# A delta rule on raw feature-major q and k, its products regrouped around the levels of the inverse, and other ends of the projections

## The diff under test

- The convolution stage stores q and k feature-major as they leave the SiLU, stores k and v token-major, and ScalarE takes the sums of squares of the turned q and k rows. Its loops are unrolled.
- The lengths of q and k are no longer applied to q and k. They are folded into the diagonal matrices at the inverse's start, into v and into the epsilon of the output's norm; these small tables are made beside the gate projection, which also applies the gate's SiLU.
- The cumulated decays come back from DRAM as broadcast rows, are cut by an added mask on GpSimd and go through the exponential on ScalarE.
- The delta rule subtracts the state's part from v ahead of the inverse, so neither U nor W is made; all its products but those of the levels are cut into two groups of four heads and issued between the levels.
- In the output projections the residual sums wait for their own tile, and two of the last four norms go to ScalarE and GpSimd.

The waits of the new delta rule functions and some helpers are left out.

```diff
--- before.py
+++ after.py
...
+        def beside(t):
+            return t > HALF_T and t % 2 == 1
+        def wait_finished(eng, t):
+            if beside(t):
+                eng.wait_ge(finished[1], (t - HALF_T) // 2 + 1)
+            else:
+                eng.wait_ge(finished[0], t + 1 if t <= HALF_T else HALF_T + (t - HALF_T) // 2 + 1)
...
+            def norm_beside(t):
+                act.wait_ge(nmr_done, (t - HALF_T) // 2 + 1)
+                act.activation(y[:, t], y[:, t], ACT.Identity, bias=shift[:, (t - HALF_T) // 2], scale=rstd[:, t]).then_inc(normed, 1)
+            if hi is None:
+                norm_beside(HALF_T + 1)
+                norm_beside(HALF_T + 3)
+            else:
                 for t in range(TT):
+                    if t in (2, 4):
+                        norm_beside(HALF_T + t - 1)
                     act.wait_ge(turned, t + 1)
                     act.copy(hi[:, :, t * P:(t + 1) * P], turned_ps(t)).then_inc(hi_copied, 1)
...
+                    if last and t < HALF_T - 1:
+                        mm.then_inc(tile_done, 1)
...
+                hf = t // HALF_T
+                if t % HALF_T < HALF_T - 1:
+                    dve.wait_ge(tile_done, (HALF_T - 1) * hf + t % HALF_T + 1)
+                else:
+                    dve.wait_ge(step_done, 2 + k_tiles * (hf + 1))
...
-            dve.wait_ge(step_done, 2 + 2 * k_tiles)
             add_resid(HALF_T)
             for t in range(HALF_T, TT):
                 if t + 1 < TT:
                     add_resid(t + 1)
                 tile_moments(t)
-            for t in range(HALF_T, TT):
+            for t in range(HALF_T, TT, 2):
                 centre(t)
                 turned_lo(t - HALF_T)
                 finish(t)
+                turned_lo(t - HALF_T + 1)
...
+                if beside(t):
+                    pool.wait_ge(rstd_ready, 2 * t + 2)
+                    pool.tensor_tensor(shift[:, (t - HALF_T) // 2], mean_var[:, t, 0:1], rstd[:, t], ALU.mult).then_inc(shifted, 1)
+                    pool.wait_ge(shifted, (t - HALF_T) // 2 + 1)
+                    pool.tensor_scalar(shift[:, (t - HALF_T) // 2], shift[:, (t - HALF_T) // 2], -1.0, None, ALU.mult
+                                       ).then_inc(nmr_done, 1)
+            pool.wait_ge(affine_in, 32)
+            for t in (HALF_T + 1, HALF_T + 3):
+                i = (t - HALF_T) // 2
+                pool.wait_ge(normed, i + 1)
+                pool.tensor_tensor(y[:, t], y[:, t], gain_b[:], ALU.mult).then_inc(scaled, 1)
+                pool.wait_ge(scaled, i + 1)
+                pool.tensor_tensor(y[:, t], y[:, t], bias_b[:], ALU.add).then_inc(finished[1], 1)
...
+            def square_rows(j):
+                for t in range(TT):
+                    act.activation(squares[:, t], turn[:, j % 2, t], ACT.Square, accum_out=sumsq[:, t, j:j + 1]
+                                   ).then_inc(squared, 1)
+                act.wait_ge(squared, TT * (j + 1))
+            def copy_out(j):
+                s, i = j % 2, j - Q
+                act.wait_ge(stored[s], 16 * (i // 2))
+                act.copy(rows[:, s], turn[:, s]).then_inc(copied, 1)
+                act.wait_ge(copied, i + 1)
+                act.dma_start(out[:, :, i * P:(i + 1) * P].rearrange("t p n -> p t n"), rows[:, s]).then_inc(stored[s], 16)
...
+                act.activation(conv[:, s], acc[:, s], ACT.Copy, scale=tap(j, GDN_CONV - 1)).then_inc(tap_done, 1)
+                if j + 2 < n_tiles:
+                    split_hi(j + 2)
+                act.wait_ge(acc_free, j + 1)
+                act.activation(conv[:, s], conv[:, s], ACT.Silu).then_inc(silu_done, 1)
                 act.wait_ge(turned, j + 1)
+                if j < QK:
+                    square_rows(j)
+                if j >= Q:
+                    copy_out(j)
...
+    def lengths(pool):
+        pool.memset(half[:], 0.5).then_inc(len_step, 1)
+        pool.tensor_scalar(k_len[:], k_sumsq, 1e-6, None, ALU.add).then_inc(len_step, 1)
...
+        pool.tensor_tensor(k_len[:], k_len[:], half[:], ALU.pow).then_inc(len_step, 1)
+        pool.tensor_scalar(q_eps[:], q_sumsq, GDN_DK * EPS, GDN_DK * 1e-6 * EPS, ALU.mult, ALU.add).then_inc(len_step, 1)
...
+        pool.tensor_tensor(cc[:], c[:], c_next[:], ALU.mult).then_inc(len_step, 1)
...
+            def kk(m, q):
...
+                for h in in_group(q):
+                    mm = pe.matmul(c_ps[q][:, h % HG], x_t[:, m % 2, H + h], x_t[:, m % 2, H + h], start=True, stop=True)
+                mm.then_inc(kk_done, 1)
+            def qk(m, q):
...
+                for h in in_group(q):
+                    mm = pe.matmul(d4_ps[q][:, h % HG], x_t[:, m % 2, H + h], x_t[:, m % 2, h], start=True, stop=True)
+                mm.then_inc(qk_done, 1)
...
+            def k_state(n, q):
...
+                for h in in_group(q):
+                    mm = pe.matmul(c_ps[q][:, h % HG], k_et[:, h], state[:, n % 2, h], start=True, stop=True)
+                mm.then_inc(ks_done, 1)
+            def outputs(n, q):
+                s = n % 2
...
+                for h in in_group(q):
+                    pe.matmul(d4_ps[q][:, h % HG], q_et[:, s, h], state[:, s, h], start=True, stop=False)
+                    mm = pe.matmul(d4_ps[q][:, h % HG], attn[:, s, h], v_new[:, h], start=False, stop=True)
+                mm.then_inc(o_done, 1)
+            def new_values(n, q):
...
+                for h in in_group(q):
+                    mm = pe.matmul(v_ps[q][:, h % HG], xt[:, h], u[:, h], start=True, stop=True)
+                mm.then_inc(v_done, 1)
...
+            def key_values(n, q):
...
+                for h in in_group(q):
+                    mm = pe.matmul(d4_ps[q][:, h % HG], k_d[:, n % 2, h], v_new[:, h], start=True, stop=True)
+                mm.then_inc(kv_done, 1)
...
+            first_x(0)
+            for n in range(TT):
+                more = n + 1 < TT
+                for l in range(1, LEVELS + 1):
+                    for q in range(2):
+                        products_b(n, l, q)
+                    if l == 1:
+                        k_state(n, 0)
+                    if l == 2 and n > 0:
+                        outputs(n - 1, 0)
+                    if l == 3 and more:
+                        kk(n + 1, 0)
+                    if l == 4 and more:
+                        qk(n + 1, 0)
+                    for q in range(2):
+                        products_x(n, l, q)
+                    if l == 1:
+                        k_state(n, 1)
+                    if l == 2 and n > 0:
+                        outputs(n - 1, 1)
+                    if l == 3 and more:
+                        kk(n + 1, 1)
+                    if l == 4 and more:
+                        qk(n + 1, 1)
                 for q in range(2):
+                    new_values(n, q)
+                if more:
+                    first_x(n + 1)
...
+                    turn_out(n - 1)
                 for q in range(2):
+                    key_values(n, q)
+            for q in range(2):
+                outputs(TT - 1, q)
+            turn_out(TT - 1)
...
+            def decays(m):
+                s = m % 2
+                act.wait_ge(gc_in[s], 16 * (m // 2) + 16)
+                act.wait_ge(decay_cut, m + 1)
+                for h in range(H):
+                    act.activation(decay[:, h], decay[:, h], ACT.Exp, bias=neg_gc[:, m, h:h + 1]).then_inc(decay_exp, 1)
...
+                    act.wait_ge(k_et_done, m)
+                    act.wait_ge(q_et_done, m)
+                act.activation(exp_row[:], gc_row[:, s], ACT.Exp).then_inc(exp_row_done, 1)
...
+            def decayed_keys(m, q):
+                dve.wait_ge(kk_done, 2 * m + q + 1)
+                dve.wait_ge(decay_exp, H * (m + 1))
...
+                    dve.wait_ge(t_done, LV * (m - 1))
+                dve.tensor_tensor(group(b_mat[:, m % 2], q), c_ps[q], group(decay, q), ALU.mult).then_inc(b_done, 1)
+            def start(m):
+                s = m % 2
+                dve.wait_ge(b_done, 2 * m + 2)
+                dve.wait_ge(diag_done, 2 * m + 2)
...
+                    dve.wait_ge(xt_placed, 2 * (m - 1))
+                for half in (low, high):
+                    dve.tensor_tensor(xt_blk[half, s], b_mat[half, s, :, half], first_c[half], ALU.mult).then_inc(first_done, 1)
+                dve.wait_ge(first_done, 2 * m + 2)
+                dve.tensor_tensor(xt_blk[:, s], xt_blk[:, s], unit_c[:], ALU.add).then_inc(start_done, 1)
+            def decayed_queries(m, q):
+                dve.wait_ge(qk_done, 2 * m + q + 1)
...
+                    dve.wait_ge(o_done, 2 * (m - 1))
+                dve.tensor_tensor(group(attn[:, m % 2], q), d4_ps[q], group(decay, q), ALU.mult).then_inc(attn_done, 1)
...
+            def rests(n, q):
+                dve.wait_ge(ks_done, 2 * n + q + 1)
+                dve.wait_ge(v_s_done, n + 1)
...
+                    dve.wait_ge(v_done, 2 * n)
```

(205 more changed lines are left out.)

727 lines of the change are left out of this document (298 added, 429 removed).

## The program it belongs to

```python
def _odd_mixer(x, w_in, conv_w, a_log, dt_bias, norm_w, w_out):
    hproj = x @ w_in
    qkv = jax.nn.silu(_causal_dwconv(hproj[..., :3 * GDN_W], conv_w))
    gate = hproj[..., 3 * GDN_W:4 * GDN_W]
    ...
    q = _l2norm(_heads(qkv[..., :GDN_W], GDN_HEADS).astype(F32)) * (GDN_DK ** -0.5)
    k = _l2norm(_heads(qkv[..., GDN_W:2 * GDN_W], GDN_HEADS).astype(F32))
    v = _heads(qkv[..., 2 * GDN_W:], GDN_HEADS).astype(F32)
    ...
    o = _rms(_gated_delta_rule(q, k, v, beta, g)) * norm_w.astype(F32)
    o = (_merge(o) * jax.nn.silu(gate.astype(F32))).astype(x.dtype)
    return o @ w_out

def _gated_delta_rule(q, k, v, beta, g):
    ...
    diff = gc[..., :, None] - gc[..., None, :]
    decay = jnp.where(tri, jnp.exp(jnp.where(tri, diff, 0.0)), 0.0)
    kb = k * beta[..., None]
    a_mat = jnp.eye(c, dtype=F32) + jnp.where(strict, jnp.einsum('bhnid,bhnjd->bhnij', kb, k) * decay, 0.0)
    rhs = jnp.concatenate([v * beta[..., None], kb * jnp.exp(gc)[..., None]], -1)
    sol = lax.linalg.triangular_solve(a_mat, rhs, left_side=True, lower=True, unit_diagonal=True)
    u, w = sol[..., :dv], sol[..., dv:]
    attn = jnp.where(tri, jnp.einsum('bhnid,bhnjd->bhnij', q, k) * decay, 0.0)
    ...
    def step(state, inp):
        qd_n, u_n, w_n, attn_n, kd_n, gl_n = inp
        v_new = u_n - jnp.einsum('bhcd,bhde->bhce', w_n, state)
        o_n = jnp.einsum('bhcd,bhde->bhce', qd_n, state) + jnp.einsum('bhij,bhje->bhie', attn_n, v_new)
        state = state * jnp.exp(gl_n)[..., None, None] + jnp.einsum('bhcd,bhce->bhde', kd_n, v_new)
        return state, o_n
```

## The kernel as it stood

| what | value |
|---|---|
| time, median of three runs | 3397.13 us |
| time of the profiled execution | 3395.88 us |
| its span in the profile | 3394.1 us |
| PE, DVE, ACT, POOL busy, share of the span | 90%, 42%, 29%, 9% |
| convolution stage's first weight load | 1640.8 us |
| gate stage's first load | 1946.2 us |
| delta rule's first load | 2060.8 us |
| output projection's first load | 2496.2 us |
| TensorE busy from 2300 to 2350 us | 42.58 of 50 us, granted clock 0.97 |
| VectorE busy from 2300 to 2350 us | 31.01 of 50 us |
| GpSimd busy from 2300 to 2350 us | 16.60 of 50 us |

### One profiled run, no edit

One profiled execution on the slowest core, in us unless ns is written; L12 is line 12 of the kernel. 1 busy time (PEld: TensorE's weight loads), 2 busy tenths in 40 slices (PEclk: granted clock), 3 DMA queues, 4 the chain that ended last, 5 costly groups with the idle time before them and its releaser, 6 DMA issues. The chain is left out here.

```text
span 3394.1 us, 47099 instructions
## 1 busy us (share of the span) xinstructions
PE 3065.0 (90%) x18740; PEld 2583.5 (76%) x18740; DVE 1442.1 (42%) x2152; ACT 1000.2 (29%) x1276; POOL 315.3 (9%) x316
## 2 busy tenths in 40 slices
PE   8999888988799999899799796888876999998997
PEld 6888677867688888788588675877865788887885
DVE  4111055836444333353544324666537334433354
ACT  3112146722223322222233222433322222221221
POOL 0000083311000000000000003323201000000000
PEclk9999998989899999999899898999988999999998
DMA  4222242342211110423222222011032111111322
GB/s 151 99 99 99 79 172 72 112 149 87 88 42 45 49 49 25 161 93 105 81 93 87 72 75 88 27 52 52 8 125 100 62 49 40 46 49 65 133 93 105
DMA packets 119076, 278.10 MB, mean 82 GB/s; under 512 B 33456, under 2 KB 59184, under 8 KB 108464
## 3 DMA queue, kind: packets, MB, share of 16 engines
q1 hardware_dynamic: 80656, 234.50, 20.0%
q10 hardware_dynamic: 38304, 41.95, 3.6%
HBM read 219.66 MB, written 56.75 MB: 81 GB/s over the span
## 5 line engine op out<-in xcount | busy, mean ns | idle before, releaser
L301 PE MATMUL ffn_up_acc<-ffn_x_hi,ffn_up_w_hi 128*128 128x512 f32 x1408 | 435.6, 391 | 26.6 <-DVE ffn_up_w_lo L339 26.6
L301 PE MATMUL ffn_up_acc<-ffn_x_lo,ffn_up_w_hi 128*128 128x512 f32 x1408 | 434.9, 390 | 0.0
L301 PE MATMUL ffn_up_acc<-ffn_x_hi,ffn_up_w_lo 128*128 128x512 f32 x1408 | 434.3, 390 | 0.0
L345 DVE SCALAR_TENSOR_TENSOR ffn_up_conv<-ffn_up_acc,ffn_up_taps,ffn_up_conv 128x1023 f32<-128x1023 f32 x88 | 112.9, 1283 | 565.9 <-ACT ffn_up_conv L317 565.9
L301 PEld LDWEIGHTS ffn_up_acc<-ffn_x_hi,ffn_up_w_hi 128*128 128x128 f32 x1408 | 265.1, 188 | 82.5 <-issue 27.4
L317 ACT ACTIVATE ffn_up_conv<-ffn_up_acc,ffn_up_taps 128x1024 f32<-128x1024 f32 x88 | 106.3, 1208 | 704.4 <-PE ffn_up_acc L301 704.4
L301 PEld LDWEIGHTS ffn_up_acc<-ffn_x_lo,ffn_up_w_hi 128*128 128x128 f32 x1408 | 265.4, 188 | 55.4
L301 PEld LDWEIGHTS ffn_up_acc<-ffn_x_hi,ffn_up_w_lo 128*128 128x128 f32 x1408 | 265.0, 188 | 55.2
L467 PE MATMUL ffn_down_acc<-ffn_down_w_hi,ffn_down_a_hi 128*128 128x512 f32 x704 | 219.1, 393 | 26.6 <-DVE ffn_down_w_lo L503 23.8
L235 PE MATMUL even_in_acc<-even_in_w_hi,even_x_hi 128*128 128x512 f32 x576 | 225.2, 391 | 14.2 <-DVE even_x_lo L198 14.2
L236 PE MATMUL even_in_acc<-even_in_w_lo,even_x_hi 128*128 128x512 f32 x576 | 225.0, 391 | 0.0
(11 more groups left out here) (348 smaller groups left out, 5530.2 us busy)
## 6 DMA issues: line engine op xcount, KB each, us to landing
ffn_up_w_raw<-in_ffn_up SPq DMA_DIRECT2D x44, 1024.0 KB, 4.8
ffn_down_w_raw<-in_ffn_down SPq DMA_DIRECT2D x88, 512.0 KB, 3.4
even_in_w_raw<-in_ev_w_in SPq DMA_DIRECT2D x18, 1024.0 KB, 6.5
hp<-even_in_stage ACTq DMA_DIRECT2D x18, 1024.0 KB, 4.2
even_out_w_raw<-in_ev_w_out SPq DMA_DIRECT2D x24, 512.0 KB, 3.4
odd_qkv_w_raw<-in_od_w_qkv SPq DMA_DIRECT2D x24, 512.0 KB, 3.4
qkv<-odd_qkv_rows ACTq DMA_DIRECT2D x24, 512.0 KB, 3.2
gdn_x<-qkv SPq DMA_DIRECT2D x8, 1536.0 KB, 8.3
```

What stands on the lines that cost most here:

```text
L301: mm = pe.matmul(acc[:, s, g, tok], ww[:, s, g, k], xx[:, k, tok], start=(k == 0 and ww is w_hi and xx is xhi), stop=(k == KD - 1 and ww i ...
L345: dve.scalar_tensor_tensor(out=c[:, 1:SEQ], in0=acc[:, s, g, 0:SEQ - 1], scalar=tap(j, g, 1), in1=c[:, 1:SEQ], op0=ALU.mult, op1=ALU.add). ...
```

## Expected

TensorE was taken to set the pace nearly everywhere. From 3397 us, less 66 (products), 16 (masks), 12 (first chunk) and 24 (projection ends), plus 6 (squares, gate), came 3285 us, 8 times in 10 between 3255 and 3325.

## Timing with the edit

Change in run time: -1.7%.

The kernel after the change takes 3341.02 us, the median of four runs (3337.84 to 3345.81), against 3398.03 us before. The ratio is 0.9834 with a 95% interval of 0.9819 to 0.985: faster, by half of the 112 us that were forecast. The profiled execution took 3337.84 us with a span of 3336.1 us.

The account below looks back on a forecast made before the run.

Parts of the forecast that it names:

- TensorE loses 8.2 us of products a chunk: Delta rule: decay products, the product for W and four turns of q and k leave TensorE, 66 us over eight chunks.
- Masks come back sooner: Delta rule: VectorE loses normalised copies and squares; with products spread through six levels, 2 of 7 idle us won, 16 in all.
- GpSimd's 23 us fit under a chunk of 38 to 39 us: Delta rule: GpSimd's added work, some 23 us a chunk at 2.0 to 2.8 us per 128x1024 operation, still fits.
- way to slower: GpSimd and VectorE hold each other up, chunks grow to 53 us, squares stall the convolution; about 3425 us, slower with chance 0.04.
- The first chunk's preparation is 12 us shorter: Delta rule, first chunk: its preparation no longer has a chain of turns, about 12 us less.
- The ends of four projections save 24 us: Projection ends: three of four sums go under the last products, half the norms leave VectorE; 6 us saved in each.
- 6 us given back by the squares and the gate: Convolution and gate stages: ScalarE squares 128 small tiles, just under TensorE's pace, and the gate has more steps; 6 us added.

## Afterwards

### Why the prediction missed

The prediction had the change save 112 us and reach 3285 us, between 3255 and 3325; it saved 57, and the time of 3341.02 us lies above the range.

The main cause: GpSimd's new work ran at the same time as VectorE operations that take both operands from SBUF and lie on the path between the levels of the inverse. The three operations that start the next chunk's inverse took 7.2 us where they take 2.1 us with GpSimd idle. TensorE waited 6.3 us for the mask behind them and 2.3 us for another one behind the outputs' last multiplication (2.6 us instead of 1.2), and ran at half its clock for some microseconds behind each wait. With only GpSimd's order changed, so that it did that work in a stretch in which it had been idle, the start took 2.1 us again and the kernel 3298.21 us; with VectorE's last multiplication also moved behind the last level, 3273.55 us, TensorE at its full clock and most steady chunks of 35.9 us instead of 47.9. Of these 12.0 us a chunk, 7.5 are idle time of TensorE (9.1 us instead of 1.6, nearly all of it the two waits, of which 1.2 us stay) and 4.6 the clock (TensorE busy 38.8 us instead of 34.3 with the same products); the two are rounded. That 3273.55 us lies near the forecast of 3285 is in part chance: in that kernel the idle time of a steady chunk fell by 5 to 6 us, where 2 were forecast, and the savings that were forecast elsewhere came out smaller.

The trace of the kernel before already held the price. There VectorE's normalising of k met GpSimd's work, while that of q, of the same shape and also with both operands in SBUF, met none:

```profile
2214.09 1.22 DVE L2023 TENSOR_TENSOR gdn_q_n<-gdn_x,gdn_norm 128x1024 f32<-128x1024 f32 x1
...
2250.21 2.46 DVE L2018 TENSOR_TENSOR gdn_k_n<-gdn_x,gdn_norm 128x1024 f32<-128x1024 f32 x1
```

```profile
2251.55 2.88 POOL L2127 TENSOR_TENSOR gdn_k_d<-gdn_x,gdn_factor 128x1024 f32<-128x1024 f32 x1
```

The normalising of k took 2.46 us instead of 1.22, GpSimd's operation beside it 2.88 instead of 1.90, and TensorE waited 2.1 us for the mask behind them.

The Trainium skill, page "SBUF — State Buffer", section "Who interferes with whom", says that a VectorE instruction with two SBUF inputs contends with a GpSimd instruction that reads SBUF, and that one SBUF input does not contend (outside the two-port modes). Its section "SBUF: two separate sides" adds that the one that comes first holds the shared port pair for its whole length. The traces agree: the start's operations end 0.6 us behind a joint between two GpSimd operations, the two GpSimd operations that begin at these joints took 2.34 us instead of 1.90, and VectorE's product of a PSUM tile with the decays took 1.27 us for two groups beside a working GpSimd and 1.28 us beside an idle one.

Point by point:

- **TensorE loses 8.2 us of products a chunk.** Right in kind, somewhat too large: at full clock it was busy 41.2 us before, and 34.3 us with GpSimd's order and VectorE's multiplication both moved, 6.9 us less. The first chunk, whose next start met an idle GpSimd, did fall by 9.1 us. In the steady chunks after the change the low clock took 4.6 us back.
- **Masks come back sooner, and GpSimd's 23 us fit under a chunk of 38 to 39 us.** This is the step that failed. The chunk took 47.9 us (and the forecast's own terms, 49.4 less 8.2 and 2, give 39.2). GpSimd's sum was right (23.3 us), and in the delta rule TensorE never waited for GpSimd directly. But a sum that fits says nothing of where it falls: it came in one run behind the outputs, on top of VectorE's start, so TensorE waited 6.3 us for the mask behind it. The idle time of TensorE rose from 6.6 to 7.6 us a chunk to 9.1 instead of falling by 2. The prediction's way to slower did name VectorE and GpSimd holding each other up, and gave it too little weight.
- **The first chunk's preparation is 12 us shorter.** Mis-sized: from the stage's first load to the first product of a level it went from 34.3 to 29.2 us, 5.1 us. The first start, too, met GpSimd, and took 7.0 us.
- **The ends of four projections save 24 us.** Mis-sized: some 17 us. A token tile's last products take only 1.36 us (six of 0.227 us), so in the last projection two of the four sums, and not three, were through when the products ended. GpSimd's four small steps for the last tile took 4.7 us instead of the 1.2 of an earlier tile while VectorE worked beside it, and GpSimd ended 9.5 us behind VectorE. So the time from the last product to the end went from 23.9 to 24.5 us. The 2.5 us that this stage saved come from the products' own stretch, which ended 3.2 us earlier: 1.4 us of it is a wait between the halves that is gone, and TensorE's clock over the stage's first 20 us was 0.78 instead of 0.70, for which the runs show no cause. In the output projection of the second layer TensorE also waited 5.8 us for GpSimd's last additions.
- **6 us given back by the squares and the gate.** Too much: the convolution stage grew by 0.1 us and the gate by 0.5. The squares and the readings of their sums took ScalarE 33.4 and 28.6 us, but TensorE stayed busy for all 200 us from 1700 to 1900 us, as before.

The remaining 4.5 us of the difference lie in stages that the change does not touch (most of it retention, 2.2, and dilated attention, 1.5); the runs do not say why.

### What to carry to other kernels

Where work moves to GpSimd, its sum is not the question: ask which VectorE operations on two SBUF operands it will meet, and whether those stand on the path. Put its work where VectorE reads PSUM, or where nothing waits for VectorE. And price a wait of TensorE at more than its length: here the products behind the waits lost 4.6 us a chunk to the clock, on top of 7.5 us of waiting.

### What the runs showed of the hardware

A VectorE operation of 0.7 us with both operands in SBUF took about 2.5 us beside a working GpSimd (4.97 us for two of 64x512 elements, 2.27 us for one of 128x512), while one with an operand in PSUM kept its time (1.27 us for two of 128x512 beside a working GpSimd, 1.28 beside an idle one). GpSimd's own operations were stretched less, from 1.90 to 2.34, from 2.35 to 2.79 and from 1.04 to 2.02 us, but its smallest ones several times: 0.22 to 1.14 us for one value per partition. The granted clock of a chunk stood at 1.00 with the same products once the two waits were gone (in three of four steady chunks; 0.96 in the fourth), and at 0.86 with them.
